# An output projection as seven half-depth products per 2x2 block of tiles, in two passes over the tokens

### What does this kernel compute?

```python
# x: (8, 2048, 2048) float32; w_out: (2048, 2048); all mixers are causal per frame
h = concatenate([meta, x])                       # 16 meta tokens in front
xn = rmsnorm(h, norm_g)
v_c, g_c, z_c, u_s, z_s, gl_c, gl_s = split(xn @ w_in)
y_c = conformer_conv(v_c, g_c, z_c, ...)         # 1024 channels
y_s = s5_scan_and_glu(u_s, z_s, ...)             # 1024 channels
merged = sigmoid(gl_c + b) * (y_c @ w_conv) + sigmoid(gl_s + b) * (y_s @ w_ssm)
h = h + merged @ w_out                           # the change acts on this line
out = rmsnorm(h, final_g)[:, 16:, :]             # and on the norm behind it
```

### What does the change do?

The 2048x2048 weight matrix is taken in halves of its input channels ("low", "high") and in blocks of 512 output channels. A unit `u` is a pair of token tiles times two such blocks. Its four results come from seven products of half the depth (8 matmuls each) in place of eight. Three of the products take sums of tiles of `m` (s1, s2, s4) and one a difference written in place (s3), and four take sums of weight blocks (t1 to t4), which VectorE makes during the merge. Units 0 to 7 make the first 1024 output channels of all tokens, units 8 to 15 the other 1024, with the pairs in reverse order. Between the passes the first halves of `h` and the sums of `m` go out to DRAM (`h_b`, `s_b`) and come back, the norm is finished in the second pass, and GpSimd adds the shared partial results into `h`. The diff is cut; the last unit, whose additions VectorE does, has steps of its own.

```diff
+        if i in (0, 8):
+            for blk in ("11", "12", "22", "21"):
+                yield "tb", 1 - i // 8, blk
+        if i == 17:
+            for blk in ("11", "21", "22"):
+                yield "w7", 0, blk
+            yield "x5", 0
...
+            if i in sums and n in (1, 3):
+                yield ("tw",) + sums[i] + (n // 2,)
+            if i == 31 and n == 1:
+                yield "s12", 0
+    yield from (("s4", 0), ("s3", 0), ("x5", 1), ("x5", 2))
+    for blk in ("11", "21", "t2", "t1"):
+        yield "w7", 1, blk
...
 def out_steps():
     yield ("fg",)
-    for t in range(3):
-        yield "x5", t
-    for t in range(2):
-        for n in range(3):
-            yield "o", t, n
-    for t in range(2):
-        yield from (("o", t, 3), ("fin", t))
-    for t in range(2, NTILE - 1):
-        for n in range(4):
-            yield "o", t, n
-        yield "fin", t
-    yield ("olast",)
+    for u in range(NU):
+        for n in (1, 2, 6, 5, 3, 7, 4):
+            yield "op", u, n
+            if n == 5 and u + 1 < 8:
+                yield "s12", u + 1
+            if n == 3 and u + 1 < 8:
+                yield "s4", u + 1
+            if n == 7 and u + 1 < 8:
+                yield "s3", u + 1
+            if n == 6 and u > 0:
+                yield "sq", u - 1
+            if n == 5 and 0 < u < 9:
+                yield "x5", u + 2
+                if u == 8:
+                    yield "x5", 11
+            if n == 5 and u >= 8:
+                yield "gin", u
+            if n == 3 and u > 8:
+                yield "fin", u - 1, 0
+                if u + 3 < NU:
+                    yield "x5", u + 3
+            if n == 4 and u > 8:
+                yield "fin", u - 1, 1
+            if n == 3 and 8 <= u + 1 and 9 <= u + 1 < NU:
+                yield "sin", u + 1
+            if n == 3 and u == NU - 1:
+                yield ("gfg",)
+    yield ("tail",)
...
         def mt(k, t):
             return M[:, k, t * 128:(t + 1) * 128]
+        def pair(u):
+            return u if u < 8 else 15 - u
+        def hx(u):
+            return u % 3 if u < 8 else (2, 0, 1, 3)[u % 4]
+        def sbuf(u):
+            return 0 if u < 8 else u % 2
+        def low(t):
+            return M[:, 0:8, t * 128:(t + 1) * 128]
+        def high(t):
+            return M[:, 8:16, t * 128:(t + 1) * 128]
+        def o_product(u, n):
+            q, i = pair(u), sbuf(u)
+            left = {1: lambda k: mt(k, 2 * q), 2: lambda k: mt(k + 8, 2 * q), 3: lambda k: S4[i][:, k],
+                    4: lambda k: mt(k + 8, 2 * q + 1), 5: lambda k: SA[i][:, 0, k], 6: lambda k: SA[i][:, 1, k],
+                    7: lambda k: mt(k, 2 * q + 1)}[n]
+            return left, {1: "11", 2: "21", 3: "22", 4: "t4", 5: "t1", 6: "t2", 7: "t3"}[n]
         def z_product(u, n):
...
-                elif kind == "o":
...
+                elif kind == "op":
+                    u, n = a
+                    c = u // 8
+                    left, blk = o_product(u, n)
                     bk = next8()
...
+                    if u < 8:
+                        w.wait_ge(*dve_made.at(("m", ORDER[-1], u // 2)))
+                    if n in (5, 6, 3):
+                        if u <= 8:
+                            w.wait_ge(*dve_made.at(({5: "s1", 6: "s2", 3: "s4"}[n], pair(u))))
+                        else:
+                            w.wait_ge(*s_in[u % 2].at(u))
+                    if n == 7 and u < 8:
+                        w.wait_ge(*dve_made.at(("s3", u)))
+                    if c == 0 and blk in TSUMS:
+                        w.wait_ge(*dve_made.at(("tw", 0, blk, 1)))
+                    else:
+                        w.wait_ge(*w7_in[c][blk].at(0))
+                    for k in range(8):
+                        last = e.matmul(ps[bk], left(k), W7[c][blk][:, k, :], start=k == 0, stop=k == 7)
+                    last.then_inc(*tile_done.next(("op", u, n)))
         def scalar_prog(e):
...
+                elif kind == "op":
+                    u, n = a
+                    if n == 1:
+                        if u > 0:
+                            w.wait_ge(*pool_made.at(("h11", u - 1)))
+                            w.wait_ge(*dve_read.at(("op", u - 1, 6)))
+                        else:
+                            w.wait_ge(*tile_done.at(("mc", ORDER[-1], 3)))
...
+                elif kind == "sq":
+                    u, = a
+                    q = pair(u)
+                    w.wait_ge(*pool_made.at(("h12", u)))
+                    w.wait_ge(*pool_made.at(("h21", u)))
+                    for i in range(2):
+                        acc = (SSQ if u < 8 else SQ2)[:, 2 * q + i:2 * q + i + 1]
+                        if u > 0:
+                            w.wait_ge(*act_made.at(("hsq", u - 1, i)))
+                        e.activation(out=JK[i], in_=HX[hx(u)][:, i], func=AF.Square, accum_out=acc).then_inc(
+                            *act_made.next(("hsq", u, i)))
+                    if u >= 8:
+                        w.wait_ge(*dve_made.at("part"))
+                        w.wait_ge(*act_made.at(("hsq", u, 1)))
+                        for i in range(2):
+                            t = 2 * q + i
+                            last = e.activation(out=SQ2[:, t:t + 1], in_=SQ2[:, t:t + 1], func=AF.Sqrt, bias=SSQ[:, t:t + 1],
+                                                scale=1.0 / D)
+                        last.then_inc(*act_made.next(("hrms", u)))
...
+                elif kind == "s12":
+                    u, = a
+                    w.wait_ge(*dve_made.at(("m", ORDER[-1], u // 2)))
+                    if u > 0:
+                        w.wait_ge(*tile_done.at(("op", u - 1, 5)))
+                        w.wait_ge(*s_out.at(u - 1))
+                    e.tensor_tensor(out=SA[0][:, 0], in0=low(2 * u + 1), in1=high(2 * u + 1), op=ALU.add).then_inc(
+                        *dve_made.next(("s1", u)))
+                    w.wait_ge(*dve_made.at(("s1", u)))
+                    e.tensor_tensor(out=SA[0][:, 1], in0=SA[0][:, 0], in1=low(2 * u), op=ALU.subtract).then_inc(
+                        *dve_made.next(("s2", u)))
+                elif kind == "s4":
+                    u, = a
+                    w.wait_ge(*dve_made.at(("s2", u)))
+                    if u > 0:
+                        w.wait_ge(*tile_done.at(("op", u - 1, 3)))
+                    else:
+                        w.wait_ge(*tile_done.at(("mc", ORDER[-1], 3)))
+                    e.tensor_tensor(out=S4[0], in0=high(2 * u), in1=SA[0][:, 1], op=ALU.subtract).then_inc(
+                        *dve_made.next(("s4", u)))
+                elif kind == "s3":
+                    u, = a
+                    e.tensor_tensor(out=low(2 * u + 1), in0=low(2 * u), in1=low(2 * u + 1), op=ALU.subtract).then_inc(
+                        *dve_made.next(("s3", u)))
+                elif kind == "op":
+                    u, n = a
+                    if n == 1:
+                        continue
+                    h = HX[hx(u)]
+                    h11, h12, h21, h22 = h[:, 0, 0:512], h[:, 0, 512:1024], h[:, 1, 0:512], h[:, 1, 512:1024]
+                    p = ps[bank["op", u, n]]
+                    def half(out_, add):
+                        return e.scalar_tensor_tensor(out=out_, in0=p, scalar=0.5, in1=add, op0=ALU.mult, op1=ALU.add)
+                    w.wait_ge(*x5_in[hx(u)].at(u))
+                    w.wait_ge(*tile_done.at(("op", u, n)))
+                    if n == 2:
+                        half(h11, h11).then_inc(*dve_read.next(("op", u, 2)))
+                    elif n == 6:
+                        w.wait_ge(*act_read.at(("op", u, 1)))
+                        if u > 0:
+                            w.wait_ge(*pool_made.at(("h21", u - 1)))
+                        half(TU, TT1).then_inc(*dve_read.next(("op", u, 6)))
+                    elif n == 5:
+                        w.wait_ge(*dve_read.at(("op", u, 6)))
+                        if u > 0:
+                            w.wait_ge(*pool_made.at(("h22", u - 1)))
+                        half(TV, TU).then_inc(*dve_read.next(("op", u, 5)))
+                    elif n == 3:
+                        half(h12, h12).then_inc(*dve_read.next(("op", u, 3)))
+                    elif n == 7:
+                        half(h22, h22).then_inc(*dve_made.next(("o22", u)))
+                        half(TU, TU).then_inc(*dve_read.next(("op", u, 7)))
+                    else:
+                        half(h21, h21).then_inc(*dve_read.next(("op", u, 4)))
...
                 elif kind == "fin":
...
+                    u, part = a
...
+                    if part == 0:
+                        w.wait_ge(*act_made.at(("hrms", u)))
+                        e.reciprocal(out=RST[:, t:t + 2], in_=SQ2[:, t:t + 2]).then_inc(*dve_made.next(("hinv", u)))
+                        w.wait_ge(*dve_made.at(("hinv", u)))
                         w.wait_ge(*fg_in.at(0))
...
```

(151 more changed lines are left out.)

175 lines of the change are left out of this document (98 added, 77 removed).

### What does the profiler show before the change?

One profiled execution on the slowest core, in us unless ns is written; L12 is line 12 of the kernel. 1 busy time (PEld: TensorE's weight loads), 2 busy tenths in 40 slices (PEclk: granted clock), 3 DMA queues, 4 the chain that ended last, 5 costly groups with the idle time before them and its releaser, 6 DMA issues.

```text
span 1603.3 us, 23318 instructions; the slowest of 8 cores (1598.3 to 1603.3 us)
## 1 busy us (share of the span) xinstructions
PE 1562.8 (97%) x8518; PEld 749.9 (47%) x8518; DVE 906.7 (57%) x1362; ACT 500.2 (31%) x740; POOL 158.2 (10%) x252
## 2 busy tenths in 40 slices
PE   6899999999999999999999999899999999999998
PEld 3454555555554444455544444344444444444444
DVE  4663898999920003657738556875444587343333
ACT  4763677777721110003312343222200000011112
POOL 1001223333200001000000000000000000000000
PEclk9999999999999999999999999999999999999999
DMA  8913345555496309924403896446574563454442
GB/s 219 265 53 65 72 95 118 95 103 112 97 146 124 63 1 116 112 35 65 70 16 49 144 165 116 79 80 121 121 193 119 138 187 96 158 210 149 145 150 109
DMA packets 113985, 183.10 MB, mean 114 GB/s; under 512 B 74305, under 2 KB 83649, under 8 KB 105025
## 3 DMA queue, kind: packets, MB, share of 16 engines
q0 software_dynamic: 18864, 69.74, 29.4%
q1 hardware_dynamic: 36642, 96.92, 17.7%
q10 hardware_dynamic: 58368, 14.95, 5.9%
HBM read 202.15 MB, written 41.94 MB: 152 GB/s over the span
## 4 chain that ended last, share of the span: by engine, by line
PE 88%; DVE 5%; DMA 2%; issue 2%; ACT 1%; ACTq 1%; DVEq 0%; POOL 0%; SPq 0%; POOLq 0%
PE ps L675 19%; PE ps L808 16%; PE ps L670 14%; PE ps L691 14%; PE ps L920 12%; PE ps L741 5%; PE ps L889 3%; DMA xt<-x 2%; PE ps L878 1%; ACTq L1167 1%; DVE xs L1273 1%; PE ps L823 1%; ACT xs L961 0%; PE ps L698 0%; PE ps L824 0%
## 5 line engine op out<-in xcount | busy, mean ns | idle before, releaser
L808 PE MATMUL ps<-xm,wr 128*128 128x512 bf16 x1280 | 292.2, 379 | 0.0
L670 PE MATMUL ps<-wb,xm 128*128 128x512 bf16 x1024 | 223.9, 380 | 0.0
L691 PE MATMUL ps<-wo,m 128*128 128x512 bf16 (+1 forms) x1040 | 221.2, 376 | 0.0
L808 PEld LDWEIGHTS ps<-xm,wr 128*128 128x128 bf16 x1280 | 121.9, 98 | 129.1
L691 PEld LDWEIGHTS ps<-wo,m 128*128 128x128 bf16 x1040 | 101.8, 98 | 119.5
L670 PEld LDWEIGHTS ps<-wb,xm 128*128 128x128 bf16 x1024 | 100.0, 98 | 119.8 <-issue 1.6
L1200 ACT ACTIVATE jk<-h 128x2048 bf16<-128x2048 f32 x15 | 28.7, 1912 | 393.7 <-DVE h L1676 393.7
L920 PE MATMUL ps<-xm,zw 128*128 128x512 bf16 x528 | 121.8, 380 | 2.0 <-DVE xm L1595 2.0
L741 PE MATMUL ps<-wu,xm 128*128 128x512 bf16 x512 | 117.4, 387 | 2.0 <-DVE xm L1285 2.0
L675 PE MATMUL ps<-ys,mv 128*128 128x512 bf16 x512 | 110.7, 379 | 0.0
L675 PE MATMUL ps<-yc,mv 128*128 128x512 bf16 x512 | 110.7, 379 | 0.0
(11 more groups left out here) (246 smaller groups left out, 1992.2 us busy)
## 6 DMA issues: line engine op xcount, KB each, us to landing
zw<-wm POOLq DMA_DIRECT2D x44, 512.0 KB, 8.1
xt<-x SPq DMA_DIRECT2D x16, 1024.0 KB, 8.5
gr<-gscr SPq DMA_DIRECT2D x32, 512.0 KB, 5.4
x<-x SPq DMA_DIRECT2D x16, 1024.0 KB, 7.0
out<-h SPq DMA_DIRECT2D x15, 1024.0 KB, 4.5
wr<-wm POOLq DMA_DIRECT2D x20, 512.0 KB, 7.2
gscr<-gst SPq DMA_DIRECT2D x20, 512.0 KB, 6.9
wob<-wo POOLq DMA_DIRECT2D x8, 1024.0 KB, 31.1
```

What stands on the lines that cost most here:

```text
L670: last = e.matmul(ps[bk], xmt(t, k), wt[:, k, :], start=k == 0, stop=k == 15)
L691: last = e.matmul(ps[bk][:, 0:cs.stop - cs.start], mt(k, t), WO[n][:, k, cs], start=k == 0, stop=k == 15)
L808: last = e.matmul(ps[bk], WR[i % 4][:, k, :], XM[:, n, k, :], start=k == 0, stop=k == 15)
```

### What were the times without the change?

| | value |
|---|---|
| median of 3 runs | 1607.36 us |
| the profiled execution's own time | 1604.88 us |
| its span, slowest core (the eight: 1598.3 to 1603.3) | 1603.3 us |
| TensorE matmul busy | 1562.8 us, 97% |
| VectorE busy | 906.7 us, 57% |
| ScalarE busy | 500.2 us, 31% |
| GpSimd busy | 158.2 us, 10% |
| matmuls of the output projection (L691) | x1040, 221.2 us |
| chain that ended last: TensorE, VectorE, DMA | 88%, 5%, 2% |
| HBM traffic over the span | 152 GB/s |

### What was predicted before the run?

The prediction took TensorE to bound the output projection and SyncE's request order the second pass: 1607 - 28 (matmuls saved) + 44 (second-pass waits) + 7 (later end) = 1630 us, 8 times in 10 between 1608 and 1648.

### What happened to the run time?

The kernel now needs 4.8% more time.

The changed kernel takes 1684.28 us (median of 4 runs, 1681.28 to 1685.02) against 1607.38 before (median of 4): a ratio of 1.0478, 95% interval 1.0464 to 1.0492. Some executions of any kernel here are several per cent longer because the cores of one half of the chip get a lower clock; the ratios leave these out, a median can hold some, and so the ratios are what to compare. Between the two profiled executions the span grew from 1603.3 to 1682.0 us, 78.7 us.

What follows compares the result with a forecast made beforehand.

Steps and rivals of the forecast that it cites:

- the main place: Second pass: it hangs on SyncE's order, the sums for unit u+1 requested only behind the output write of unit u-1.
- the waits of the second pass: TensorE waiting for sums: about 7.9 us in each of units 10 to 13, 3.5 in 14 and 15, 5 in 9.
- The step on the saved matmuls: Output projection: seven products in place of eight leave 896 of 1024 matmuls, 128 x 0.216 = 27.6 us fewer.
- the landing of the write: Second pass, units 9 to 12: the reload of x waits for the output write of unit u-1 to land, 4.5 us.
- From the issue of the reload of x to the landing of the sums: Second pass: x and the sums, 1.75 MB, take about 6.4 us, since 2 MB take 7.0.
- the two scalings: Second pass, VectorE after product 3: two half-length scalings, 2.35 us; with the halving (0.7) and gaps 3.6 us.
- The turn between the passes: Unit 9, behind 3.75 MB between the passes, loses about 5 us.
- In the first pass nothing else should bind: First pass: evictions take 4.8 us of VectorE per unit, spills have slack, and half the gain should stand.
- The end: After the last matmul: the scaling of unit 14 in VectorE's queue makes the end, 7.5 us before, some 7 later.
- The way to a faster kernel: Second pass: sums land before product 6, writes landing in about 2 us and VectorE early; not slower, about 1590 us.
- The other danger: Second-pass traffic: 4.75 MB per unit need about 13 us even at the peak 379 GB/s, carrying the time over 1640 us.

### Why was the prediction wrong in size, and right about the main place?

The forecast was 1630 us, between 1608 and 1648, from 27.6 us of matmuls saved, 44 us of waits in the second pass and 7 us at the end. It came to 1684. The 54 us between are four steps of the sum: the waits of the second pass, mis-sized by 24.2 us; the slower matmuls behind every wait, 17.3 us, for which there was no term; a wait of 10.0 us in the first pass, where nothing was to bind; and 3.9 us at the end. (They add up to 55.4.)

**The main cause is the order of SyncE's queue in the second pass.** The reload of the sums that TensorE needs was asked for behind the scaling of the unit before, the landing of its 1 MB write and the reload of x. TensorE stood 68.2 us for it. With that one request moved ahead, and every byte kept, these waits fell to 28.4 us, the second pass from 181.4 to 135.8 us and the ratio to the kernel before from 1.0478 to 1.0277. The rest of the second pass's excess over the 96.7 us that its matmuls need, in the order in which it was undone: 14.2 us for the two reloads that waited for writes just issued (121.6 us without), 17.4 us for traffic (104.2 us with 3.75 MB a unit in place of 4.75, the writes of the first half of the output left out), 7.5 us left. By the medians over the cores (six of the eight where two ran slower throughout) the four steps are 46, 15, 14 and 7 us.

**The step on the saved matmuls was right**: 7 products in place of 8, 128 of 0.216 us, and the same pace wherever the engine did not wait.

**The waits were named right and sized too small.** The prediction had 7.9 us in each of units 10 to 13, 3.5 in units 14 and 15, about 5 in unit 9, 44 in all; measured were 10.4 to 11.3, 4.6 and 5.2, and 14.9, 68.2 in all. Of the terms, the landing of the write was right (4.5 forecast, 4.0 measured). Two were not. From the issue of the reload of x to the landing of the sums I put 6.4 us, from 2 MB in 7.0; in unit 11 it was 8.6 us (1554.19 to 1562.8). A further megabyte of writes, issued right behind the sums, made most of the difference: with those writes left out, and the reload of h in their place, it was 7.0 us (1553.33 to 1560.3), and the waits were 1.7 to 2.0 us shorter. What the sums would take with nothing behind them no run shows. And the two scalings were put at half a whole-row scaling each, 2.35 us for both, and took 3.5. In the last unit, where GpSimd adds nothing, the pair took 2.48 us; in unit 10 the first alone took 2.30 us, with a GpSimd addition running beside it, and the second 1.28. The turn between the passes was the worst: 14.9 us for 5. The prediction counted the 3.75 MB of reloads there, and they took from 1497.96 to 1512.6 us. It had nothing for what stands ahead of them: they wait for the last spill of `h`, which took 10.5 us (1487.48 to 1497.96). Three weight blocks of the second pass, issued at 1472 to 1476 us, were still landing in the first 3.6 us of that spill; how much of the 10.5 us is theirs stays open.

**A term was missing: the clock.** Behind each of the eight waits the granted clock was at the lower level for over half of the time that the next 16 matmuls took (0.55 to 0.73 granted in windows over them), which made them 17.3 us longer in all. The prediction had no term for it: it took the pace of the gapless stage before for all matmuls of a stage that would have eight gaps.

**"In the first pass nothing else should bind" was wrong.** Unit 2 waited 10.0 us: the spill (the write to DRAM) of the sums of unit 1 was queued behind two loads of x, four weight blocks and the gain vector, and VectorE might not overwrite the sums until it had landed. With the weight blocks and the gain vector asked for later that wait was gone, and the one at the turn between the passes grew to 29.8 us (1691.95 us in all). The first pass took 109.0 us where its matmuls need 96.7, so that of the 13.8 us which it was to gain under 2 were left. The prediction checked the spill in the steady state, where it has slack, and not behind the loads at the start.

**The end** was called 7 us later and came 10.9 later, by the named mechanism, the scaling of unit 14 (5.0 us in VectorE's queue), and by the multiplication of the last unit's reloaded `h` by the gain (2.35 us), which was not named.

**The way to a faster kernel** asked for writes that land in about 2 us and a VectorE that is early. The write took 4.0 us and VectorE was not early, since its two scalings took 3.5.

**The other danger**, traffic of 4.75 MB per unit at some 13 us, was no part of the sum. In the change it stayed hidden, for the DMA engines were but 59% busy at 201 GB/s over the second pass. With the waits gone it set the pace, at 307 GB/s and 15.9 us a unit, not at the 379 GB/s that the prediction took from the busiest slice of the kernel before, a slice of under 6 us. Such peaks stand in every trace here; over whole units, reads and writes together, the rate came to 307.

Nor would the right order have made the change pay. The best order tried here, with the sums asked for first and no reload waiting for a write just issued, still took 1.0154 times the time before (interval 1.0117 to 1.0190): 27.6 us less of matmuls, against 24.9 us of second pass over its matmuls (121.6 - 96.7), 8.5 us of wait in unit 2, and an end of 26.7 us where 7.5 were.

### What carries over to other kernels?

When a change trades matmuls for traffic in one in-order queue, write down for one unit what each request stands behind, a wait for a landing included, and follow it around until it closes; that ring, not the busy shares, gives the unit's time. Then divide the unit's bytes by a rate seen over tens of microseconds, not by a peak slice. And check the turns between stages by themselves, since loads that nothing needs yet stand there in front of those that TensorE waits for; to every wait of TensorE of 4 us or more add the slower matmuls that follow, 1.3 to 2.8 us here.

### What did the runs show of the hardware?

**Matmuls behind a wait.** After waits of 4.6 to 14.9 us in the changed kernel, 16 matmuls of 128x512 took 4.93 to 6.44 us instead of 3.62. The extra does not grow with the wait: 6.44 us behind 5.23, 4.93 behind 10.44. Of shorter waits in the reordered kernels some cost nothing more (3.61 us behind 2.38) and some did (5.30 behind 2.63).

**GpSimd beside VectorE.** A VectorE operation with two SBUF operands of 128x1024 float32 took 2.30 us while a GpSimd addition of 128x512 ran, and 1.28 alone. Timelines of VectorE and, in the second block, of GpSimd, of the changed kernel:

```profile
1546.46 2.30 DVE L1869 SCALAR_TENSOR_TENSOR hx<-hx,rst,fg 128x1024 f32<-128x1024 f32 x1
```

```profile
1546.42 1.26 POOL L2033 TENSOR_TENSOR hx<-hx,tp 128x512 f32<-128x512 f32 x1 [14.10 <-DVE hx L1821]
```

The scaling that followed it, with GpSimd idle, took 1.28 us, and the pair took 3.4 to 3.5 us in each of units 9 to 14. In the last unit, where VectorE does the additions, it took 2.48. The Trainium skill ("GPSIMD Engine Reference", section "1. Specifications") names the SBUF interfaces as shared with VectorE where its instruction has two SBUF inputs. The trace agrees: all 112 evictions from PSUM, with one SBUF operand, took 0.67 to 0.69 us, the one at 1526.13 us too, which ran inside a GpSimd addition (1525.76 to 1527.0).

**DMA rate with eight cores at work.** With the sums asked for first and no reload waiting for a write just issued, one core moved 307 GB/s over 60 us, reads and writes mixed, at 95% busy DMA engines. The Trainium skill ("DMA: Bandwidth & Descriptors", section "Specifications") puts a core's share of HBM at about 358 GB/s; by that figure a unit's 4.98 million bytes would take 13.9 us, an estimate. Units took 15.9 us; the measurement decides.
